# Squaring the hidden state on GpSimd instead of ScalarE in the recurrent stage of a hybrid encoder layer

## The chip, the cores and the metric

One core of one Trainium2 chip runs the whole kernel. The metric is the device time of one execution in microseconds (us). Three executions of the kernel before took 1047.79, 1048.75 and 1050.83 us; the median is 1048.75 us. The engines are named as in the profile: PE is TensorE, ACT is ScalarE, DVE is VectorE, POOL is GpSimd, SP issues the DMAs.

## What is computed

One layer of a streaming encoder for 1024 prompt rows and 64 sample rows, held together in tiles of 1092 columns. A normalised input is projected by one large matrix. Group A goes through a short convolution and a gated linear recurrence (RG-LRU) over eight blocks of 128 channels, group B through an indexer, a selection of the best keys per query and attention. Each group is normalised over its channels, gated, and both go through the output projection. The part that matters here:

```
r  = sigmoid(u_block @ w_r + b_r);  gi = sigmoid(u_block @ w_i + b_i)
a  = exp(-8 * r * softplus(-lam));  mult = sqrt(1 - a*a)
h  = scan over t:  h[t] = a[t] * h[t-1] + mult[t] * gi[t] * u[t]
ya = rms_norm(h, g_a) * silu(za)      # needs, per position, the sum of h*h over all 1024 channels
```

## The kernel before, in words

Every engine has its own queue, written out by hand, and runs it strictly in order; semaphores join the queues. fp32 products are made from three matmuls of parts (high times high, high times low, low times high), so each weight tile is first copied to a rounded high part by ACT (`w_hi`, L1208) and then POOL subtracts it to get the low part (`w_lo`, L1008).

The recurrent (LRU) stage has eight steps, one for each block of 128 channels, the first seven in a loop. They are pipelined: while DVE finishes step i, PE projects the inputs of step i+1. Step by step:

- PE projects the za tile of this step (24 times three matmuls), then the xa tile of the next, then does the gate matmuls (`conv_hi`, `conv_lo` against `gw_hi`, `gw_lo`), for which it waits for POOL's `conv_lo` (L1051), and then a small product for the output gate (L1742).
- ACT splits the weights (L1208), reads the projections (L1224), computes the gates with Sigmoid (L1226), Tanh (L1378), Exp (L1379) and a Square of the decay into `mult` (L1383), starts the next convolution (L1346), takes the Sqrt (L1387), waits for DVE's other taps and rounds the convolution to `conv_hi` (L1351). Then it waits for DVE's scan and squares `hidden` into `mult` (L1392). Only after that comes the next step with its `w_hi`.
- DVE runs one round of the selection over four score tiles (MAX8 and MATCH_REPLACE8, L2145 and L2149, work that belongs to group B), then `mult` (L2179), two small copies and three taps of the next convolution (L2168 to L2171), the product with the gate (L2188), the scan into `hidden` (L2193), a small copy to `lasts` (L2195), the product `y_a` (L2198), and then two more selection rounds.
- POOL's queue in one step is: `gate_i` (L1056), `gw_lo` (L1047), one `w_lo` (L1008), `conv_lo` (L1051), the sum `hsq += mult` (L1061, with `mult` holding hidden*hidden), another `w_lo`.

The semaphore `lru` counts DVE's writes: `i * 7 + 6` says that the scan of step i is done. `hsq_step` counts two per step: the square, then the sum. The next step's ACT square of the decay (L1383) and DVE's scan wait for `i * 2 + 1`, the sum of the step before. SP's `store_ya` waits for `y_a`, its `load_values` after the last step waits for `hsq_step` 17.

After the LRU stage PE projects the z_b tiles, DVE ends the selection, the keys and values are split, and the attention passes run in an order planned in advance. The last step of the LRU stage (i = 7) is outside the loop; in it the round of the convolution is left out, so ACT goes from the Sqrt to the square and then to the weights of the z_b tiles.

Of the kernel before, what the change touches and what calls it, by code (L numbers as in the profile page):

```python
# [24 lines left out]
ACT = mybir.ActivationFunctionType  # L25
# [327 lines left out]
def build(nc, a):  # L353
    def sem(name):
        return nc.alloc_semaphore(name)
# [99 lines left out]
    mult = z.take("mult", [P, TP], F32)  # L455
    hidden = z.take("hidden", [P, TP], F32)
# [151 lines left out]
    lru = sem("lru")  # L608
    hsq_step = sem("hsq_step")
# [81 lines left out]
    with block:  # L691
# [304 lines left out]
        def _(pool):  # L996
# [60 lines left out]

            def square_hidden(i):

                pool.wait_ge(hsq_step, i * 2 + 2)  # L1060
                pool.tensor_tensor(hsq[:, :], hsq[:, :], mult[:, :], ALU.add).then_inc(hsq_step, 1)  # L1061

# [5 lines left out]
            with pool.Fori(0, 7) as i:  # L1068
                gate_conv(i)
                split_gates(i + 1)  # L1070
                split_w(i * 2 + (J_LRU + 5), (J_LRU + 1) % 2)
                split_conv(i + 1)
                square_hidden(i)
                split_w(i * 2 + (J_LRU + 6), J_LRU % 2)
# [17 lines left out]
            scale_zb(0)  # L1092
            split_w(J_ZB + 3, (J_ZB + 3) % 2)
            square_hidden(7)
            for m in range(1, KT - 1):
                scale_zb(m)
# [27 lines left out]
            for kind, n in PLAN["POOL"]:  # L1124
# [10 lines left out]
                elif kind == "gate":  # L1135
                    i, g = PASSES[n]
# [22 lines left out]
        def _(act):  # L1159
# [42 lines left out]
            def split_w(slot, loads, s_before=None, width=P):  # L1202


                act.wait_ge(w_landed[slot], loads * 16)
                if s_before is not None:
                    act.wait_ge(set_ready, s_before)
                nc.scalar.activation(w_hi[:, slot, :, 0:width], w_raw[:, slot, :, 0:width], ACT.Copy).then_inc(w_hi_done, 1)  # L1208
# [7 lines left out]
            def read_set(s, dst, func, m=P, bias=None, cols=all_cols):  # L1216

                for c in range(NCH):
                    act.wait_ge(set_ready, s * 3 + (c + 1))
                    b = 3 * (read_set.parity) + c  # L1220
                    d = dst[0:m, cols(c)]
                    src = ps[0:m, b, 0:cols(c).stop - cols(c).start]
                    if bias is None:
                        x = nc.scalar.activation(d, src, func)  # L1224
                    else:
                        x = nc.scalar.activation(d, src, func, bias=bias)  # L1226
                    x.then_inc(set_read, 1)
                read_set.parity = 1 - read_set.parity
# [89 lines left out]
            def take_cols(dst, i):  # L1318
                return nc.scalar.activation(dst[:, :].unsqueeze(2), vec[:, :].rearrange(
                    "p (v b) -> p v b", b=KT)[:, :, bass.ds(i, 1)], ACT.Copy)  # L1320
# [4 lines left out]
            def gcol(v):  # L1325
                return gate_cols_now[:, v // 8:v // 8 + 1]

            def read_xa(i, s):

                take_cols(conv_cols, i).then_inc(conv_cols_done, 1)  # L1330
                act.wait_ge(taps, i * 3 + 1)
                read_set(s, padded[:, 3:3 + TP], ACT.Copy)
                act.wait_ge(set_read, s * 3 + 3)
                act.wait_ge(conv_cols_done, i + 1)
                nc.scalar.activation(padded[:, S0:S0 + 3], conv_cols[:, V_SC // 8:V_SC // 8 + 3],
                                     ACT.Copy).then_inc(pad_edge, 1)

            def first_tap(i):


                act.wait_ge(gw_in, i * 32 + 32)
                nc.scalar.activation(gw_hi[:, :, :], gw_raw[:, :, :], ACT.Copy).then_inc(gw_hi_done, 1)
                act.wait_ge(pad_edge, i + 1)
                if not isinstance(i, int) or i > 0:
                    act.wait_ge(gated_u, i)
                nc.scalar.activation(conv[:, :], padded[:, 0:TP], ACT.Identity, bias=ccol(V_CB),  # L1346
                                     scale=ccol(V_CW)).then_inc(tap0, 1)

            def round_conv(i):
                act.wait_ge(taps, i * 3 + 4)  # L1350
                nc.scalar.activation(conv_hi[:, :], conv[:, :], ACT.Copy).then_inc(conv_hi_done, 1)  # L1351
# [7 lines left out]
            def lru_step(i, last):  # L1359

                s0 = i * SETS_PER_STEP + (S_LRU + 1)
                read_set.parity = (S_LRU + 1) % 2
                split_w((J_LRU + 1) % 2, i + ((J_LRU + 3) // 2 + 1), s0 * 3 + 3)
                take_cols(gate_cols_now, i).then_inc(gate_cols_done, 1)

                act.wait_ge(lru, i * 7 + 1)
                read_set(s0, silu_z[:, :], ACT.Silu)
                if last:
                    read_zb(0, s0 + 1)
                else:  # L1370
                    read_xa(i + 1, s0 + 1)
                act.wait_ge(gate_cols_done, i + 1)
                read_set(s0 + 2, gate_r[:, :], ACT.Sigmoid, bias=gcol(V_BR))
                read_set(s0 + 3, gate_i[:, :], ACT.Sigmoid, bias=gcol(V_BI))
                split_w(J_LRU % 2, i + ((J_LRU + 4) // 2 + 1), s0 * 3 + 6)

                act.wait_ge(set_read, s0 * 3 + 9)
                nc.scalar.activation(tanh_t[:, :], gate_r[:, :], ACT.Tanh, scale=gcol(V_DECAY))  # L1378
                nc.scalar.activation(decay_t[:, :], gate_r[:, :], ACT.Exp, scale=gcol(V_DECAY + 8)).then_inc(decays, 1)  # L1379
                act.wait_ge(decays, i * 2 + 1)  # L1380

                act.wait_ge(hsq_step, i * 2 + 1)
                nc.scalar.activation(mult[:, :], decay_t[:, :], ACT.Square).then_inc(decays, 1)  # L1383
                if not last:
                    first_tap(i + 1)
                act.wait_ge(mult_sq, i + 1)
                nc.scalar.activation(mult[:, :], mult[:, :], ACT.Sqrt).then_inc(mult_done, 1)  # L1387
                if not last:
                    round_conv(i + 1)

                act.wait_ge(lru, i * 7 + 6)
                nc.scalar.activation(mult[:, :], hidden[:, :], ACT.Square).then_inc(hsq_step, 1)  # L1392

            def read_zb(m, s):

                slot = (J_ZB + m) % 2
                act.wait_ge(staged[slot], 16 * (m // 2) + 80)
                read_set(s, stage[:, slot, :], ACT.Silu)

            with act.Fori(0, 7) as i:  # L1400
                lru_step(i, False)
            lru_step(7, True)

            def split_q(p_):
# [74 lines left out]
            for kind, n in PLAN["ACT"]:  # L1479
# [9 lines left out]
                elif kind == "hi":  # L1489
                    p_, t = TURNS[n]  # L1490
                    i = PASSES[p_][0]
# [927 lines left out]
```

## Time and profile before

| | |
|---|---|
| time, median of 3 runs | 1048.75 us |
| the profiled execution | 1048.75 us, of which its span is 1047.0 us |
| mean granted TensorE clock | 0.987 |
| PE busy | 981.0 us (94%) |
| DVE busy | 805.1 us (77%) |
| ACT busy | 507.4 us (48%) |
| POOL busy | 390.2 us (37%) |

Busy times are sums over the whole span. The LRU stage lies between about 345 and 600 us. A row of the time line has the start, the duration, the engine and line, the output and inputs with their shapes, and in square brackets the idle time of the engine before it with what ended that idle time. Instructions that follow each other on one engine without a gap overlap in the rows by 0.04 to 0.1 us.

### The profile page before, as it was taken

What the parts mean: (1) busy time and instruction counts of PE and PEld (TensorE: products, weight loads), DVE (VectorE), ACT (ScalarE), POOL (GpSimd) and SP (SyncE); (2) the same over time, 40 slices, a digit from 0 to 9 for tenths busy, and PEclk for the clock granted to TensorE, in tenths of its full rate; (3) what the DMA queues carried; (4) which work ended last, traced back from release to release, by engine and by line L of the source; (5) the groups of instructions that cost most, each with busy time, mean ns of one, the idle gap of its engine ahead of it and who ended that gap; (6) DMA issues with size and microseconds to landing.
All of it is one profiled execution on the core that took longest, in us unless ns stands there. A gap on an engine that the chain in (4) does not pass through costs nothing.

```text
span 1047.0 us, 16041 instructions
## 1 busy us (share of the span) xinstructions
PE 981.0 (94%) x5626; PEld 884.5 (84%) x5626; DVE 805.1 (77%) x1529; ACT 507.4 (48%) x853; POOL 390.2 (37%) x257
## 2 busy tenths in 40 slices
PE   5989897899999999999999998999999899999995
PEld 3679765799989999999999998979888788787884
DVE  1677799999999889999999998677777436552545
ACT  4433465421122577788776523688767634121111
POOL 0123565412210343455544547256543551221220
PEclk9989999999999999999999999899999999999998
DMA  9703001123324122232232353335332454233222
GB/s 300 227 16 102 20 1 43 43 83 104 104 82 131 46 64 65 64 86 86 86 86 62 114 157 119 96 83 146 101 101 82 120 176 137 68 124 89 73 81 80
DMA packets 128277, 100.74 MB, mean 96 GB/s; under 512 B 12176, under 2 KB 119200, under 8 KB 128224
## 3 DMA queue, kind: packets, MB, share of 16 engines
q1 hardware_dynamic: 128224, 100.04, 32.3%
q8 instruction: 32, 0.52, 0.2%
q14 instruction: 21, 0.17, 0.1%
HBM read 74.04 MB, written 25.99 MB: 96 GB/s over the span
## 4 chain that ended last, share of the span: by engine, by line
PE 60%; issue 18%; POOL 9%; DVE 4%; DMA 4%; ACT 3%; SPq 1%; POOLq 0%; ACTq 0%; DVEq 0%
PE ps L674 17%; PE ps L676 17%; PE ps L675 17%; PE ps L1858 2%; DVE scores L2109 2%; POOL conv_lo L1051 2%; POOL gate_i L1056 1%; DMA q_raw<-q_scratch 1%; POOL hsq L1061 1%; DMA x_in<-in_x_prompt 1%; PE ps L1564 1%; PE ps L1579 1%; POOL gw_lo L1047 1%; POOL w_lo L1008 1%; DMA wo_raw<-in_w_out 1%
## 5 line engine op out<-in xcount | busy, mean ns | idle before, releaser
L674 PE MATMUL ps<-h_hi,w_hi 128*128 128x364 f32 (+3 forms) x984 | 321.9, 327 | 5.1 <-DVE h_lo L2048 4.1
L675 PE MATMUL ps<-h_lo,w_hi 128*128 128x364 f32 (+3 forms) x984 | 320.9, 326 | 0.0
L676 PE MATMUL ps<-h_hi,w_lo 128*128 128x364 f32 (+3 forms) x984 | 320.7, 326 | 0.0
L1008 POOL TENSOR_TENSOR w_lo<-w_raw,w_hi 128x1024 fp32r<-128x1024 f32 (+1 forms) x41 | 100.1, 2444 | 325.1 <-ACT w_hi L1208 325.1
L674 PEld LDWEIGHTS ps<-h_hi,w_hi 128*128 128x128 f32 (+1 forms) x984 | 184.9, 188 | 6.8 <-issue 4.2
L675 PEld LDWEIGHTS ps<-h_lo,w_hi 128*128 128x128 f32 (+1 forms) x984 | 184.9, 188 | 1.2
L676 PEld LDWEIGHTS ps<-h_hi,w_lo 128*128 128x128 f32 (+1 forms) x984 | 184.7, 188 | 0.7
L2149 DVE MATCH_REPLACE8 scores<-best,scores 128x512 f32<-128x512 f32 (+6 forms) x204 | 172.3, 856 | 0.0
L2145 DVE MAX8 best<-scores 128x8 f32<-128x512 f32 (+6 forms) x204 | 162.9, 859 | 1.8
L1224 ACT ACTIVATE stage<-ps 128x364 f32<-128x364 f32 (+3 forms) x66 | 28.7, 461 | 132.3 <-PE ps L676 120.1
L1118 POOL TENSOR_TENSOR y_lo<-y_raw,y_hi 128x1024 fp32r<-128x1024 f32 x16 | 39.7, 2480 | 105.5 <-ACT y_hi L1476 105.5
L1208 ACT ACTIVATE w_hi<-w_raw 128x1024 fp32r<-128x1024 f32 (+1 forms) x41 | 43.2, 1053 | 49.0 <-PE ps L676 45.3
L2109 DVE SCALAR_TENSOR_TENSOR scores<-relu,iw,scores 128x384 f32<-128x384 f32 (+3 forms) x63 | 58.5, 970 | 3.9 <-ACT relu L1263 3.3
L1476 ACT ACTIVATE y_hi<-y_raw 128x1024 fp32r<-128x1024 f32 (+1 forms) x18 | 18.2, 1011 | 76.4 <-PE ps L676 69.8
L2381 DVE SCALAR_TENSOR_TENSOR acc<-ps,rstd,acc 128x1024 f32<-128x1024 f32 x8 | 10.3, 1284 | 56.4 <-PE ps L676 56.4
L1263 ACT ACTIVATE relu<-ps 128x384 f32<-128x384 f32 (+3 forms) x72 | 36.2, 515 | 34.3 <-DVE scores L2109 18.1
L1674 PE MATMUL ps<-ik_hi,iq_parts 128*64 128x288 f32 (+4 forms) x96 | 37.6, 392 | 15.3 <-ACT relu L1263 14.8
L674 PE MATMUL ps<-woa_hi,y_hi 128*128 128x512 f32 x128 | 50.4, 394 | 0.8 <-DVE acc L2288 0.8
L674 PE MATMUL ps<-wob_hi,y_hi 128*128 128x512 f32 x128 | 50.7, 396 | 0.0
L676 PE MATMUL ps<-wob_hi,y_lo 128*128 128x512 f32 x128 | 50.6, 395 | 0.0
L675 PE MATMUL ps<-wob_lo,y_hi 128*128 128x512 f32 x128 | 50.5, 395 | 0.0
L676 PE MATMUL ps<-woa_hi,y_lo 128*128 128x512 f32 x128 | 49.9, 390 | 0.0
(272 smaller groups left out, 2050.8 us busy)
## 6 DMA issues: line engine op xcount, KB each, us to landing
w_raw<-in_w_in SPq DMA_DIRECT2D x40, 512.0 KB, 4.2
w_mod_raw<-in_w_mod SPq DMA_DIRECT2D x8, 1024.0 KB, 12.5
y_raw<-y_scratch SPq DMA_DIRECT2D x16, 512.0 KB, 4.3
wo_raw<-in_w_out SPq DMA_DIRECT2D x10, 512.0 KB, 4.8
q_scratch<-stage SPq DMA_DIRECT2D x8, 546.0 KB, 3.6
y_scratch<-y_a SPq DMA_DIRECT2D x8, 546.0 KB, 3.5
zb_scratch<-stage SPq DMA_DIRECT2D x8, 546.0 KB, 3.6
x_in<-in_x_prompt SPq DMA_DIRECT2D x8, 512.0 KB, 8.1
```

The costliest lines, as they stand in the source:

```text
L674: nc.tensor.matmul(out, w_part_hi, x_hi, start=first, stop=False)
L675: nc.tensor.matmul(out, w_part_hi, x_lo, start=False, stop=False)
L676: return nc.tensor.matmul(out, w_part_lo, x_hi, start=False, stop=last)
L1008: pool.tensor_tensor(w_lo[:, slot, :, 0:width], w_raw[:, slot, :, 0:width], f32(w_hi[:, slot, :, 0:width]), ALU.subtract).then_inc(w_lo_do ...
L1118: pool.tensor_tensor(low, y_raw[:, e % 2, :, 0:rows_], f32(y_hi[:, e % 2, :, 0:rows_]), ALU.subtract).then_inc(y_lo_done, 1)
L1208: nc.scalar.activation(w_hi[:, slot, :, 0:width], w_raw[:, slot, :, 0:width], ACT.Copy).then_inc(w_hi_done, 1)
L1224: x = nc.scalar.activation(d, src, func)
L1263: nc.scalar.activation(dst, ps[0:rows_, 6 + u % 2, 0:n], ACT.Relu).then_inc(relu_done, 1)
L1674: nc.tensor.matmul(out, iq_parts[:, h, t0:t0 + rows_], ik_hi[:, k0:k0 + n], start=True, stop=False)
L2109: x = V.scalar_tensor_tensor(out, relu[0:rows_, v % 3, 0:n], iw[0:rows_, i, h:h + 1], out, ALU.mult, ALU.add)
L2145: V.max(w[i][1], w[i][0]).then_inc(select, 1)
L2149: V.match_replace(w[i][0], w[i][1], w[i][0], TAKEN).then_inc(select, 1)
```

## The change

The Square of `hidden` leaves ACT's queue, with the wait for the scan in front of it. POOL's queue gets the wait and the product hidden*hidden, directly in front of the sum that it already made. All eight steps are changed, since both queues use the same functions for the loop and the last step.

```diff
             def square_hidden(i):
 
+                pool.wait_ge(lru, i * 7 + 6)
+                pool.tensor_tensor(mult[:, :], hidden[:, :], hidden[:, :], ALU.mult).then_inc(hsq_step, 1)
                 pool.wait_ge(hsq_step, i * 2 + 2)
                 pool.tensor_tensor(hsq[:, :], hsq[:, :], mult[:, :], ALU.add).then_inc(hsq_step, 1)
 
@@ in lru_step of the scalar engine
                 if not last:
                     round_conv(i + 1)
-
-                act.wait_ge(lru, i * 7 + 6)
-                nc.scalar.activation(mult[:, :], hidden[:, :], ACT.Square).then_inc(hsq_step, 1)
```

## Rows read from the trace of the kernel before

**Rows 1.** Time line of PE, first gate matmul of steps 1, 6 and 7.

```profile
393.55 0.43 PE L674 MATMUL ps<-conv_hi,gw_hi 128*128 128x364 f32 x1 [1.33 <-POOL conv_lo L1051]
...
541.17 0.43 PE L674 MATMUL ps<-conv_hi,gw_hi 128*128 128x364 f32 x1 [0.49 <-POOL conv_lo L1051]
...
570.03 0.33 PE L674 MATMUL ps<-conv_hi,gw_hi 128*128 128x364 f32 x1
```

**Rows 2.** Time line of DVE: scans of steps 0, 1 and 6, one mult.

```profile
382.51 2.43 DVE L2193 TENSOR_TENSOR_SCAN hidden<-decay_t,mult 128x1092 f32<-128x1092 f32 x1
...
403.82 1.56 DVE L2179 SCALAR_TENSOR_TENSOR mult<-mult,tanh_t 128x1092 f32<-128x1092 f32 x1
...
411.68 2.43 DVE L2193 TENSOR_TENSOR_SCAN hidden<-decay_t,mult 128x1092 f32<-128x1092 f32 x1
...
559.68 2.43 DVE L2193 TENSOR_TENSOR_SCAN hidden<-decay_t,mult 128x1092 f32<-128x1092 f32 x1
```

**Rows 3.** Time line of ACT at the end of step 2.

```profile
439.69 1.12 ACT L1351 ACTIVATE conv_hi<-conv 128x1092 fp32r<-128x1092 f32 x1 [2.35 <-DVE conv L2171]
444.03 1.12 ACT L1392 ACTIVATE mult<-hidden 128x1092 f32<-128x1092 f32 x1 [3.21 <-DVE hidden L2193]
445.16 1.28 ACT L1208 ACT_TABLE_LOAD   x1
446.46 1.06 ACT L1208 ACTIVATE w_hi<-w_raw 128x1024 fp32r<-128x1024 f32 x1
```

**Rows 4.** Time line of DVE at the end of step 2.

```profile
441.56 2.43 DVE L2193 TENSOR_TENSOR_SCAN hidden<-decay_t,mult 128x1092 f32<-128x1092 f32 x1
444.13 0.17 DVE L2195 COPY lasts<-hidden 128x2 f32 x1
444.37 1.36 DVE L2198 SCALAR_TENSOR_TENSOR y_a<-hidden,vec,silu_z 128x1092 f32<-128x1092 f32 x1
```

**Rows 5.** Time line of POOL, pieces of steps 1 and 2.

```profile
403.49 0.74 POOL L1047 TENSOR_TENSOR gw_lo<-gw_raw,gw_hi 128x256 fp32r<-128x256 f32 x1
...
433.62 1.64 POOL L1047 TENSOR_TENSOR gw_lo<-gw_raw,gw_hi 128x256 fp32r<-128x256 f32 x1
447.60 2.42 POOL L1008 TENSOR_TENSOR w_lo<-w_raw,w_hi 128x1024 fp32r<-128x1024 f32 x1 [12.34 <-ACT w_hi L1208]
449.96 2.54 POOL L1051 TENSOR_TENSOR conv_lo<-conv,conv_hi 128x1092 fp32r<-128x1092 f32 x1
...
457.78 2.42 POOL L1008 TENSOR_TENSOR w_lo<-w_raw,w_hi 128x1024 fp32r<-128x1024 f32 x1 [2.77 <-ACT w_hi L1208]
```

**Rows 6.** The sum on POOL, all steps: duration ns min/median/max, first and last start.

```profile
L1061 POOL TENSOR_TENSOR hsq<-hsq,mult x8: 2542/2554/2569, 393.4 to 593.9; 128x1092 f32<-128x1092 f32 x8
```

**Rows 7.** Time line: DVE and POOL instructions that overlap.

```profile
343.30 2.40 POOL L1008 TENSOR_TENSOR w_lo<-w_raw,w_hi 128x1024 fp32r<-128x1024 f32 x1
...
343.76 1.97 DVE L2168 COPY lasts<-padded 128x3 f32<-128x3 f32 x1 [3.01 <-ACT conv L1346]
...
433.27 1.39 DVE L2179 SCALAR_TENSOR_TENSOR mult<-mult,tanh_t 128x1092 f32<-128x1092 f32 x1 [0.19 <-ACT mult L1383]
...
580.82 2.02 POOL L1080 TENSOR_TENSOR stage<-stage,vec 128x1092 f32<-128x1092 f32 x1
...
580.99 3.00 DVE L2179 SCALAR_TENSOR_TENSOR mult<-mult,tanh_t 128x1092 f32<-128x1092 f32 x1
```

**Rows 8.** Time line of the index stage: DVE against two POOL instructions.

```profile
160.62 3.12 DVE L2109 SCALAR_TENSOR_TENSOR scores<-relu,iw,scores 128x384 f32<-128x384 f32 x1
...
160.94 2.38 POOL L1008 TENSOR_TENSOR w_lo<-w_raw,w_hi 128x1024 fp32r<-128x1024 f32 x1
163.28 0.98 POOL L1035 TENSOR_TENSOR relu_pool<-relu_pool,iw 64x288 f32<-64x288 f32 x1
```

**Rows 9.** Time line of DVE and PE at the way into attention.

```profile
645.30 1.83 DVE L2239 TENSOR_TENSOR k_lo<-k_raw,k_hi 128x1600 fp32r<-128x1600 f32 x1 [3.69 <-ACT k_hi L1452]
...
655.71 0.66 PE L674 MATMUL ps<-k_hi,q_hi 128*128 128x384 f32 x1 [5.86 <-POOL q_lo L1088]
```

## The prediction

> **What bounds the kernel now.** I read the page first (PE is busy for most of the span, so a loss counts where PE waits), then the waits between 390 and 600 us, and then the time lines of PE, DVE, ACT and POOL there. What to see in them is a loop through all four engines. The scan of step 6 starts 177.17 us after that of step 0 [rows 2], so a step takes 29.53 us. PE alone needs less: between the gate matmuls of steps 6 and 7, where the second waits for nothing, lie 28.86 us [rows 1]. In most other steps PE waits for POOL's conv_lo, 1.33 us in step 1 and 0.49 us in step 6. Why conv_lo is late stands in [rows 3]: ACT has conv_hi ready at 440.81, idles 3.21 us for the scan, squares, loads a table, and only then makes w_hi (446.46), after which POOL does w_lo (447.60) and conv_lo (449.96) [rows 5], and PE starts.
>
> DVE has hardly any slack itself. From the scan of step 0 to that of step 1 are 29.17 us [rows 2], and in them DVE waits for no other engine. Its mult took 1.56 us there; without POOL in the way such an instruction takes about 1.28 us (the one of 433.27 shows 1.39 with 0.1 us of POOL work at its front [rows 7]). So DVE's own step is 29.17 - 0.28 = 28.89 us, only 0.64 us under the step of the whole loop. Whatever lengthens DVE's step by more than that sets the pace.
>
> **What the change removes.** From ACT, per step, 3.21 us of idle time and 1.12 us of square: 445.16 - 440.83 = 4.33 us. The table load stays, as it stands in front of the loop's first w_hi. So w_hi starts at 442.13 instead of 446.46 and POOL can have w_lo at about 443.27. ACT's freed time itself is worth nothing, as it waits for PE and DVE later in the step; the earlier w_lo is the point.
>
> **What it adds.** To POOL, per step, one two-input product of 128x1092. The kernel has no such product on POOL; the sum of the same shape takes 2.55 us [rows 6], the cheapest neighbour is the 2.02 us with a broadcast operand [rows 7], so 2.0 to 2.6, and I take 2.55, since both operands are full tiles. It stands behind conv_lo, so it delays neither w_lo nor conv_lo. Behind it are the sum and the second w_lo. Before, that w_lo had 2.77 us of idle time in front [rows 5], and conv_lo now comes earlier, so it is covered. The added wait for the scan costs nothing in the loop: the scan is over when conv_lo begins. In the last step scale_zb and z_b's w_lo are queued around it; those have idle POOL time in front of them, and SP's load_values comes some 6 us later, with its w_raw loads behind it, which have about as much slack.
>
> **What it moves, and this decides.** POOL's w_lo moves from a place where DVE runs the selection (MAX8 and MATCH_REPLACE8, which keep their durations beside POOL) onto DVE's scan, COPY and y_a [rows 4]. The trace shows that POOL and some DVE instructions exclude each other [rows 7]: the COPY of three columns (the like one of [rows 4] takes 0.17 us) lasts 1.97 us and ends 0.03 us after the w_lo beside it; the mult of 580.99 lasts 3.00 us and ends 1.15 us after POOL's 2.02 us. It works the other way too: gw_lo, 0.74 us alone, lasts 1.64 us when it starts inside a DVE mult, and ends 0.60 us after it [rows 5, 7]. Whoever runs finishes, the other stands still.
>
> The Trainium skill states the same in "SBUF — State Buffer", section "SBUF: two separate sides": the port pair that VectorE and GpSimd share is an exclusive lock, held for a whole instruction, and a VectorE instruction needs it in a two-port mode or with two SBUF inputs. The trace agrees (1.97 us for a COPY that is else below 0.2); by that rule the scan, with two SBUF inputs, would hold POOL off as well, and the sum is the one below.
>
> No row shows a scan beside POOL. It reads two SBUF tensors as mult does, so I take it to behave as mult. Then, in step 2's times: w_lo is asked for at 443.27, inside the scan, and waits to its end, 443.99. It ends 2.41 - 0.08 = 2.33 us later, at 446.32 (a blocked POOL instruction ends by 0.02 to 0.14 us less than its duration after DVE's; the middle). COPY (444.13) waits for that and ends at 446.34; y_a follows and ends at 446.34 - 0.08 + 1.36 = 447.62 instead of 445.73. DVE loses 1.89 us per step. Bounds from rows: nothing, if nothing collides; 1.24 if the scan does not hold POOL off (w_lo ends at 445.67, y_a at 446.97); 4.34 if conv_lo, queued right behind w_lo, gets in before y_a.
>
> **The sum.** DVE's step becomes 28.89 + 1.89 = 30.78 us, more than before by 1.25. The scan of step 6 starts at 382.51 + 6 x 30.78 = 567.19, 7.51 us later than 559.68. PE's gate matmul of step 7 then starts at 567.19 + 2.43 (scan) + 2.33 (w_lo) + 1.30 (y_a) + 2.45 (conv_lo) + 0.13 = 575.83, against 570.03: 5.8 us late. From there PE runs without a gap through the z_b tiles, and the way into attention (v_lo, key load, k_hi, q_lo, and the first logits at 655.71 [rows 9]) hangs on PE, so it keeps 5.8. DVE comes out of the stage 7.51 us late, minus 1.6 (the blocked mult of 580.99, since POOL's stage product now comes before it), plus 1.9 for the last scan: 7.8. Its 3.69 us wait for k_hi [rows 9] and the 5.8 of that chain cover this. Attention and output are untouched. Net about +5.8; as parts of the last steps are uncertain by half a us each way I take 5.5. The profiled execution took 1048.75 us, which is also the median: 1054.3 us, 0.5% slower.
>
> **The rivals.** (a) conv_lo overtakes y_a in each step. When w_lo ends, the COPY goes first, being short; conv_lo starts 0.04 us before w_lo's end and may be waiting when the COPY releases. Against it: in [rows 8] DVE waited behind w_lo and then ran before the next POOL instruction (0.98 us, where the shortest of its shape takes 0.66). For it: the same row, 3.12 us for an instruction that takes 0.61 elsewhere, shows that DVE had waited behind another POOL instruction already and w_lo still went in first. The price: DVE's step 28.89 + 4.34 = 33.23, scan 6 at 581.9 (+22.2), PE's gate matmul at about 589.2 (+19.2), DVE +24.9 against a cover of 22.9, so +21: 1070 us. If it happens in half of the steps, about 1062.
>
> (b) The scan does not hold POOL off. DVE's step is 30.13, scan 6 at 563.3 (+3.6), the gate matmul at 571.3: +1.3, 1050 us, no change to be measured.
>
> (c) Faster: the collision costs DVE less than some 0.5 us per step, because w_lo falls elsewhere, say if ACT is later by 3 us for a reason that I don't see, or COPY and y_a slip in ahead of w_lo. Then PE is no longer held by conv_lo: its gate matmul of step 1 is ready 1.33 us earlier, at 392.22, and six steps of 28.86 end at 565.4, 4.6 us before 570.03: 1044.1 us. For it speaks that w_lo is 4.3 us earlier; against it that y_a starts 1.1 us after w_lo is ready, inside its 2.4 us. The decision point is a DVE step of 29.5 us.
>
> **How the numbers follow.** Forecast case 0.45, its own range 1051 to 1058 (d from 1.6 to 2.1 us over seven steps); (a) wholly or partly 0.28; (b) 0.12; (c) 0.15. A difference of 0.3%, 3.1 us, is what a measurement can tell from no change. Faster: case (c), less its small end: 0.14. Same: (b) with the small ends of (c) and the forecast: 0.15. Slower: 0.71. The range leaves out (c) and the top of (a): 1047 to 1070.
>
> **What would show it.** Right: y_a ends about 3.6 us after the scan's end instead of 1.7, COPY L2195 lasts about 2 us instead of 0.17, w_lo beside the scan lasts over 3 us instead of 2.4, scans are 30.8 us apart, ACT's wait for hidden is gone and its waits for DVE's taps (L2171) grow, PE waits for conv_lo some 1.9 us in each step, and after 660 us every row is shifted by one amount. Steps of 33 us with y_a behind conv_lo speak for (a), w_lo lasting 2.4 us from inside the scan for (b). Steps under 29.5 us with PE not waiting for conv_lo would make it wrong, as would a DVE that comes to k_lo later than k_hi.

## The result, and the profile after

The changed kernel is slower by 2.2%.

| | before | after |
|---|---|---|
| median | 1048.72 us (1047.79 to 1050.83) | 1072.11 us (1071.50 to 1072.96) |
| ratio | | 1.0224, 95% interval 1.0207 to 1.0241 |
| profiled execution, its span | 1048.75, 1047.0 us | 1067.36, 1065.3 us |
| scan of step 0 to scan of step 6 | 177.17 us | 198.00 us |
| PE busy / DVE busy | 981.0 / 805.1 us | 990.0 / 834.0 us |

The forecast was 1054.3 us with a range up to 1070: the time is above it, and the case that came about is rival (a). The profiled execution of after is 4.75 us below its median and isn't among the four executions behind it, and neither is one of 1073.79 us. Its scan of step 0 started 2.5 us earlier than that of before, in a stretch that the change doesn't touch. So the two traces are best compared from that scan to the end of the span. Before that is 1047.0 - 382.5 = 664.5 us, after 1065.3 - 380.0 = 685.3 us: 20.8 us more. The six steps between the scans give 198.00 - 177.17 = 20.8 us. That the two are equal is in part chance: where attention begins the lag is 19.7 us, and 1.6 us come in later, at a fall of the granted clock that is shown in the last section. So the loop makes nearly all of the loss. The changed kernel run once more beside the experiments took 1071.78 us against 1050.93, ratio 1.0206 (1.0181 to 1.0232), a difference of 20.85 us.

> The changed kernel once more, beside the others on one chip: 1067 to 1074 us, scans 33.0 us apart, 2.0 to 2.4% above the kernel before.

The page of after, busy shares and the chain that ended last:

```profile
PE 990.0 (93%) x5626; PEld 895.1 (84%) x5626; DVE 834.0 (78%) x1529; ACT 497.8 (47%) x845; POOL 413.2 (39%) x265
...
PE 56%; DVE 23%; issue 12%; ACT 3%; DMA 3%; SPq 1%; POOL 1%; DVEq 1%; ACTq 0%
```

DVE has 23% of the chain, where the page of before gives it 4%. DVE's time line in after, with the rows that answer to [rows 2, 4, 9]:

```profile
380.00 2.43 DVE L2192 TENSOR_TENSOR_SCAN hidden<-decay_t,mult 128x1092 f32<-128x1092 f32 x1
...
446.00 2.43 DVE L2192 TENSOR_TENSOR_SCAN hidden<-decay_t,mult 128x1092 f32<-128x1092 f32 x1
...
448.57 2.08 DVE L2194 COPY lasts<-hidden 128x2 f32 x1
450.57 3.70 DVE L2197 SCALAR_TENSOR_TENSOR y_a<-hidden,vec,silu_z 128x1092 f32<-128x1092 f32 x1
...
578.00 2.43 DVE L2192 TENSOR_TENSOR_SCAN hidden<-decay_t,mult 128x1092 f32<-128x1092 f32 x1
...
607.62 4.32 DVE L2192 TENSOR_TENSOR_SCAN hidden<-decay_t,mult 128x1092 f32<-128x1092 f32 x1
...
665.89 1.81 DVE L2238 TENSOR_TENSOR k_lo<-k_raw,k_hi 128x1600 fp32r<-128x1600 f32 x1
```

POOL in after, answering to [rows 5]:

```profile
447.71 2.91 POOL L1008 TENSOR_TENSOR w_lo<-w_raw,w_hi 128x1024 fp32r<-128x1024 f32 x1 [11.27 <-ACT w_hi L1210]
450.59 2.52 POOL L1051 TENSOR_TENSOR conv_lo<-conv,conv_hi 128x1092 fp32r<-128x1092 f32 x1
453.08 3.05 POOL L1061 TENSOR_TENSOR mult<-hidden 128x1092 f32<-128x1092 f32 x1
456.21 2.56 POOL L1063 TENSOR_TENSOR hsq<-hsq,mult 128x1092 f32<-128x1092 f32 x1
...
606.88 2.77 POOL L1008 TENSOR_TENSOR w_lo<-w_raw,w_hi 128x1024 fp32r<-128x1024 f32 x1 [6.18 <-ACT w_hi L1210]
```

Put the two on one clock that starts with the scan of step 2 (446.00). The scan runs to 2.43. w_lo is asked for at 1.71, stands still behind the scan and ends at 4.62. COPY, asked for at 2.57, ends at 4.65, with w_lo. Now y_a and conv_lo both want to start, at 4.57 and 4.59, and conv_lo goes first: it ends at 7.11 after its plain 2.52 us, and y_a ends at 8.27, 3.70 us long. The product, queued at 7.08, ends at 10.13, 1.86 us behind y_a, so it had stood behind y_a. The order is scan, w_lo, COPY, conv_lo, y_a, product: DVE and POOL in turn. Before, y_a ended 445.73 - 441.56 = 4.17 us after the scan's start [rows 4], now 8.27: DVE loses 4.10 us per step, and 28.89 + 4.10 = 32.99 us is the step of after to within 0.01 (198.00 / 6 = 33.00).

All eight steps, duration in ns min/median/max, first and last start:

```profile
L2192 DVE TENSOR_TENSOR_SCAN hidden<-decay_t,mult x8: 2432/2432/4319, 380.0 to 607.6; 128x1092 f32<-128x1092 f32 x8
L2194 DVE COPY lasts<-hidden x8: 170/2076/2080, 382.6 to 612.0; 128x2 f32 x7, 128x2 f32<-128x2 f32 x1
L2197 DVE SCALAR_TENSOR_TENSOR y_a<-hidden,vec,silu_z x8: 3126/3694/3715, 384.6 to 612.1; 128x1092 f32<-128x1092 f32 x8
L1061 POOL TENSOR_TENSOR mult<-hidden x8: 2007/3054/3060, 387.1 to 612.0; 128x1092 f32<-128x1092 f32 x8
```

The order is the same in all seven loop steps. In step 7, behind the loop, w_lo (606.88) comes before the scan and the scan takes 4.32 us. The product alone, as the minimum shows, takes 2.01 us.

ACT in after, end of step 2, answering to [rows 3]:

```profile
445.28 1.28 ACT L1210 ACT_TABLE_LOAD   x1
446.57 1.06 ACT L1210 ACTIVATE w_hi<-w_raw 128x1024 fp32r<-128x1024 f32 x1
...
454.37 1.28 ACT L1226 ACT_TABLE_LOAD   x1 [6.61 <-DVE y_a L2197]
455.66 1.21 ACT L1226 ACTIVATE silu_z<-ps 128x364 f32<-128x364 f32 x3
```

The wait for `hidden` is gone, as the change says. Another has grown in its place: ACT may not overwrite `silu_z` until y_a of the step before has read it, and it idles 6.61 us for that. PE's gate matmuls, answering to [rows 1, 9]:

```profile
423.18 0.67 PE L674 MATMUL ps<-conv_hi,gw_hi 128*128 128x364 f32 x1 [3.98 <-ACT silu_z L1226]
...
456.19 0.43 PE L674 MATMUL ps<-conv_hi,gw_hi 128*128 128x364 f32 x1 [1.42 <-ACT silu_z L1226]
...
489.18 0.43 PE L674 MATMUL ps<-conv_hi,gw_hi 128*128 128x364 f32 x1 [3.98 <-ACT silu_z L1226]
...
586.83 0.43 PE L674 MATMUL ps<-conv_hi,gw_hi 128*128 128x364 f32 x1 [1.11 <-ACT silu_z L1226]
...
672.92 0.66 PE L674 MATMUL ps<-k_hi,q_hi 128*128 128x384 f32 x1 [6.12 <-POOL q_lo L1090]
```

PE waits for ACT's read of silu_z, which frees the space in PSUM that the gate matmul writes, and not for conv_lo: conv_lo is ready at 453.11, silu_z only from 455.66 on. Over the loop PE is busy for 183.09 us of those between 400 and 600, where it had 197.41 before, and in the list of waits between 390 and 620 us its matmuls wait for silu_z, 17.4 us in seven times.

### The profile page after: what moved, and what is told of

It reads as the page before. It is cut to its first block, busy times and chain, and to the rows that moved or that the text cites. A ratio compares the mean times of both kernels' runs of the same rounds, so it can differ in the third digit from the quotient of the medians.

```text
span 1065.3 us, 16041 instructions
## 1 busy us (share of the span) xinstructions
PE 990.0 (93%) x5626; PEld 895.1 (84%) x5626; DVE 834.0 (78%) x1529; ACT 497.8 (47%) x845; POOL 413.2 (39%) x265
## 4 chain that ended last, share of the span: by engine, by line
PE 56%; DVE 23%; issue 12%; ACT 3%; DMA 3%; SPq 1%; POOL 1%; DVEq 1%; ACTq 0%
PE ps L674 16%; PE ps L676 15%; PE ps L675 15%; DVE scores L2148 6%; DVE best L2144 4%; PE ps L1857 3%; DVE y_a L2197 3%; DVE hidden L2192 2%; DVE conv L2170 2%; DVE scores L2108 1%; DMA q_raw<-q_scratch 1%; DMA x_in<-in_x_prompt 1%; DVE mult L2187 1%; PE ps L1563 1%; PE ps L1673 1%
## 5 line engine op out<-in xcount | busy, mean ns | idle before, releaser
L1008 POOL TENSOR_TENSOR w_lo<-w_raw,w_hi 128x1024 fp32r<-128x1024 f32 (+1 forms) x41 | 106.0, 2586 | 316.2 <-ACT w_hi L1210 316.2
L675 PE MATMUL ps<-woa_lo,y_hi 128*128 128x512 f32 x128 | 49.8, 389 | 0.0
```

What stands on the lines that cost most here:

```text
L675: nc.tensor.matmul(out, w_part_hi, x_lo, start=False, stop=False)
L1008: pool.tensor_tensor(w_lo[:, slot, :, 0:width], w_raw[:, slot, :, 0:width], f32(w_hi[:, slot, :, 0:width]), ALU.subtract).then_inc(w_lo_do ...
```

## The experiments

All times are medians. "Seven steps" is the time from the scan of step 0 to the scan of step 7 in the profiled execution, from the rows of that kernel by tile; before has 382.5 to 586.9. The kernel before took 1048.72 us beside after, but 1050.93 to 1051.72 us beside the experiments. The times in the expectations were worked out from the lower figure, so ratios and steps are the better comparison.

| kernel | us | before beside it | ratio (95%) | seven steps |
|---|---|---|---|---|
| before, beside after | 1048.72 | | | 204.4 |
| after | 1072.11 | 1048.72 | 1.0224 (1.0207 to 1.0241) | 227.6 |
| 1 w_lo waits for y_a | 1049.13 | 1051.43 | 0.9963 (0.9950 to 0.9977) | 199.9 |
| 2 ACT keeps the wait for the scan | 1048.61 | 1051.43 | 0.9972 (0.9962 to 0.9983) | 202.3 |
| 3 conv_lo waits for y_a | 1058.00 | 1051.43 | 1.0061 (1.0047 to 1.0076) | 211.1 |
| 4 y_a before COPY | 1075.97 | 1051.43 | 1.0219 (1.0198 to 1.0240) | 227.0 |
| 5 square on ACT, behind w_hi | 1073.00 | 1050.93 | 1.0204 (1.0180 to 1.0228) | 227.7 |
| 6 COPY behind the selection | 1056.72 | 1050.93 | 1.0062 (1.0037 to 1.0086) | 214.0 |
| 7 y_a before COPY, silu_z released by y_a | 1070.91 | 1051.72 | 1.0175 (1.0144 to 1.0205) | 226.8 |
| 8 square on ACT behind w_hi, w_lo waits for y_a | 1045.98 | 1050.93 | 0.9958 (0.9940 to 0.9975) | 199.8 |

**1. The collision taken away.** The changed kernel, with POOL's w_lo behind y_a:

```diff
+                pool.wait_ge(lru, i * 7 + 8)
                 split_w(...)
```

> The changed kernel, and in the loop POOL waits for y_a of the step before it starts w_lo, so w_lo and conv_lo meet no two-input instruction of DVE. If the collision of w_lo and conv_lo with COPY and y_a is the whole cause: COPY L2194 lasts 0.17 us, y_a 1.36 us, scans 28.9 us apart, PE waits for conv_lo at most a few tenths; 1044 us, 0.4% faster than the kernel before, 28 us faster than the change. Rival (the added product on POOL, or something else of the change, is the cost): scans stay well above 29.5 us apart and the time above 1055 us.

DVE in this kernel:

```profile
443.63 2.43 DVE L2193 TENSOR_TENSOR_SCAN hidden<-decay_t,mult 128x1092 f32<-128x1092 f32 x1
446.21 0.17 DVE L2195 COPY lasts<-hidden 128x2 f32 x1
446.44 1.35 DVE L2198 SCALAR_TENSOR_TENSOR y_a<-hidden,vec,silu_z 128x1092 f32<-128x1092 f32 x1
```

COPY and y_a are back at 0.17 and 1.35 us, and the seven steps take 199.9 us instead of 227.6, with the product still on POOL. A wait *added* to POOL turned a kernel 2.2% slower than before into one 0.4% faster than before: PE is busy for 200.00 of the 200 us between 400 and 600. In the last step, where I added no wait, COPY (2.19 us) and y_a (3.18 us) still collide.

**2. The time of w_hi alone.** The changed kernel, ACT's wait for the scan left where it was, its square not:

```diff
                     round_conv(i + 1)
+                act.wait_ge(lru, i * 7 + 6)
```

> The changed kernel with ACT's wait for the scan kept, only the square itself moved to POOL. w_lo then starts 1.1 us earlier than before the change instead of 4.3, after y_a has ended. If the collision is the cause: y_a 1.36 to 1.5 us, scans 28.9 to 29.0 us apart, conv_lo 1.1 us earlier in each step, 1045 us (1044 to 1047). Rival (the square on POOL costs time by itself): near 1060 us or more, with y_a short all the same.

POOL in this kernel, where y_a ends at 448.03:

```profile
449.18 2.41 POOL L1008 TENSOR_TENSOR w_lo<-w_raw,w_hi 128x1024 fp32r<-128x1024 f32 x1 [11.55 <-ACT w_hi L1210]
```

w_lo is back behind y_a (1.35 us long, the COPY 0.17), and with the square on POOL the kernel is 0.3% faster than before. So the part "square from ACT to POOL" is worth a little, and the part "ACT no longer waits for the scan" costs it all.

**3. The forecast's own order.** The changed kernel, with conv_lo behind y_a:

```diff
+                pool.wait_ge(lru, i * 7 + 8)
                 split_conv(i + 1)
```

> The changed kernel with conv_lo held back until y_a is done, so that the forecast order (w_lo, COPY, y_a, conv_lo) is forced. If the order was the step that failed and the prices were right: COPY 2.07 us, y_a 1.36 us, scans 30.8 us apart, PE waits for conv_lo 1.9 us in each step, 1054 us (1052 to 1057). Rival (the prices were wrong too, the order is only part of it): scans over 31.5 us apart and 1060 us or more.

DVE, then PE in this kernel:

```profile
446.76 2.43 DVE L2193 TENSOR_TENSOR_SCAN hidden<-decay_t,mult 128x1092 f32<-128x1092 f32 x1
449.33 2.07 DVE L2195 COPY lasts<-hidden 128x2 f32 x1
451.31 1.34 DVE L2198 SCALAR_TENSOR_TENSOR y_a<-hidden,vec,silu_z 128x1092 f32<-128x1092 f32 x1
```

```profile
455.38 0.43 PE L674 MATMUL ps<-conv_hi,gw_hi 128*128 128x364 f32 x1 [1.62 <-ACT silu_z L1227]
```

y_a ends at 452.65, 5.89 us after the scan's start (before 4.17, forecast 6.06): DVE loses 1.72 us per step where I had written 1.89. The kernel is 6.6 us slower than before; my sum for this order gave 5.8 and I took 5.5. The price of the forecast case was sound to about 1 us, though 1058.00 us lies above the 1052 to 1057 that I expected. Only its order did not come about by itself. One detail missed here too: between 390 and 620 us PE waits for silu_z four times (6.6 us) and for conv_lo only twice (2.5 us).

**4. Which instruction of DVE gets the turn.** The changed kernel, with COPY and y_a exchanged:

```diff
-                V.tensor_copy(lasts[...], hidden[...]).then_inc(lru, 1)
                 dve.wait_ge(ya_out, i * 16 + 1)
                 V.scalar_tensor_tensor(y_a[...], ...).then_inc(lru, 1)
+                V.tensor_copy(lasts[...], hidden[...]).then_inc(lru, 1)
```

> The changed kernel with DVE's COPY to lasts placed behind y_a. If whoever is already waiting goes in when the other engine's instruction ends: y_a is first after w_lo (lasts 3.2 us from the scan's end), conv_lo then goes in before COPY, and COPY lasts about 2.6 us; scans stay 33 us apart, but y_a ends 2.5 us earlier, so ACT's silu_z and PE are released earlier: 1068 to 1072 us. Rival (it is the COPY's shortness that lets conv_lo in, with y_a first DVE keeps its turn): COPY 0.2 us, scans 30.8 us apart, 1054 us.

DVE, then POOL:

```profile
450.35 2.43 DVE L2192 TENSOR_TENSOR_SCAN hidden<-decay_t,mult 128x1092 f32<-128x1092 f32 x1
453.03 3.10 DVE L2195 SCALAR_TENSOR_TENSOR y_a<-hidden,vec,silu_z 128x1092 f32<-128x1092 f32 x1 [0.25 <-DVE hidden L2192]
456.05 2.50 DVE L2196 COPY lasts<-hidden 128x2 f32 x1
```

```profile
452.06 2.92 POOL L1008 TENSOR_TENSOR w_lo<-w_raw,w_hi 128x1024 fp32r<-128x1024 f32 x1 [11.26 <-ACT w_hi L1210]
454.93 3.59 POOL L1051 TENSOR_TENSOR conv_lo<-conv,conv_hi 128x1092 fp32r<-128x1092 f32 x1
458.48 2.00 POOL L1061 TENSOR_TENSOR mult<-hidden 128x1092 f32<-128x1092 f32 x1
```

Now y_a gets in ahead of conv_lo, although it is the same y_a and the same conv_lo as in after, and the COPY pays behind conv_lo. The turns are scan, w_lo, y_a, conv_lo, COPY, product. DVE's two instructions end at 458.55, 8.20 us after the scan's start, as in after (8.27), and nothing is won. By these two kernels it counts how many DVE instructions stand between the scan and the selection while POOL has work queued, not in which order the short and the long one come. I had expected of this edit that it would release silu_z earlier and take 1068 to 1072 us. It took 1075.97 us, and silu_z came no earlier: the last count of `lru`, for which ACT waits, was now the COPY's.

**5. Is it the product on POOL?** The kernel before, the square kept on ACT and only moved behind the next step's w_hi, so that w_hi is early and POOL has no product. `split_za(i)` is the split that stood at the head of step i; that of step 0 now runs ahead of the loop:

```diff
             def lru_step(i, last):
...
-                split_w((J_LRU + 1) % 2, i + ((J_LRU + 3) // 2 + 1), s0 * 3 + 3)
...
                     round_conv(i + 1)
+                    split_za(i + 1)
 
                 act.wait_ge(lru, i * 7 + 6)
                 nc.scalar.activation(mult[:, :], hidden[:, :], ACT.Square).then_inc(hsq_step, 1)
```

> The kernel before with the square still on ACT, but behind the w_hi of the next step: POOL gets no added product, yet w_lo is released as early as in the change. If the early w_lo and the order it leads to are the cause: COPY 2.07 us, conv_lo in before y_a, y_a 3.7 us or a little less, scans 33 us apart, 1070 us (1067 to 1074). Rival (the product added on POOL carries part of the cost, y_a waits for it too): scans at most 31 us apart and the time under 1060 us.

```profile
L2199 DVE COPY lasts<-hidden x8: 169/2081/2089, 390.2 to 617.8; 128x2 f32 x7, 128x2 f32<-128x2 f32 x1
L2202 DVE SCALAR_TENSOR_TENSOR y_a<-hidden,vec,silu_z x8: 1347/3694/3716, 392.2 to 617.9; 128x1092 f32<-128x1092 f32 x8
```

The same 2.08 and 3.69 us, the same 227.7 us, and a ratio of 1.0204 where the changed kernel has 1.0206 beside it. The product has no part in the loss.

**6. One DVE instruction fewer in the crowd.** The changed kernel, in the seven loop steps the COPY to `lasts` moved behind the two late selection rounds:

```diff
-                V.tensor_copy(lasts[...], hidden[...]).then_inc(lru, 1)
                 dve.wait_ge(ya_out, i * 16 + 1)
-                V.scalar_tensor_tensor(y_a[...], ...).then_inc(lru, 1)
+                V.scalar_tensor_tensor(y_a[...], ...).then_inc(lru, 2)
                 for tiles in LATE: select_round(...)
+                V.tensor_copy(lasts[...], hidden[...])
```

> The changed kernel with the COPY to lasts, in the seven steps of the loop, placed behind the two late selection rounds, away from POOL's w_lo and conv_lo. If the two engines take turns and COPY used up DVE's turn: y_a is the one that waits behind w_lo, goes in before conv_lo (y_a 3.1 us, conv_lo 3.6 us), scans 30.6 to 30.8 us apart, 1056 us (1053 to 1059). Rival (POOL keeps the port when its instructions follow each other without a gap, whatever waits): y_a above 5 us, scans 33 us apart, 1070 us or more.

```profile
444.87 2.43 DVE L2192 TENSOR_TENSOR_SCAN hidden<-decay_t,mult 128x1092 f32<-128x1092 f32 x1
447.55 3.09 DVE L2198 SCALAR_TENSOR_TENSOR y_a<-hidden,vec,silu_z 128x1092 f32<-128x1092 f32 x1 [0.25 <-DVE hidden L2192]
450.57 1.22 DVE L2144 MAX8 best<-scores 128x8 f32<-128x1024 f32 x1
```

Moving an instruction that takes 0.17 us when left alone gives back 227.6 - 214.0 = 13.6 us of the seven steps. y_a ends 5.77 us after the scan's start, and the selection, which POOL doesn't disturb, follows at once while conv_lo runs.

**7. Does DVE set the step, or PE behind silu_z?** As in 4, in the seven loop steps, but y_a alone releases silu_z:

```diff
+                V.scalar_tensor_tensor(y_a[...], ...).then_inc(lru, 2)
+                V.tensor_copy(lasts[...], hidden[...])
```

> The changed kernel with y_a directly behind the scan in the seven loop steps; y_a now counts lru up by two, so that ACT's read of silu_z waits for y_a alone, and the COPY to lasts stands behind y_a and releases nobody. DVE's own work between scan and selection is the same as before: some 3.1 us for y_a and 2.5 us for the COPY, as in the kernel with y_a ahead of the COPY, 5.6 us in all. What differs is that the silu_z that PE's gate matmul needs is released about 2.5 us earlier. Theory (DVE's queue sets the step of 33.0 us, and PE's waits for silu_z follow from DVE): steps of 32.9 to 33.0 us, 1071 to 1073 us, ratio to the kernel before 1.02, while PE's waits in front of the gate matmul shrink from 4.0 us to 1.5 us or less. Rival (the chain y_a, silu_z, PE's gate matmul sets the step and DVE waits on it elsewhere): steps shorter by 1.5 to 2.5 us, so 30.5 to 31.5 us, and 1057 to 1062 us.

```profile
L2192 DVE TENSOR_TENSOR_SCAN hidden<-decay_t,mult x8: 2432/2432/4317, 383.0 to 609.8; 128x1092 f32<-128x1092 f32 x8
```

```profile
424.20 0.43 PE L674 MATMUL ps<-conv_hi,gw_hi 128*128 128x364 f32 x1 [2.77 <-POOL conv_lo L1051]
457.07 0.43 PE L674 MATMUL ps<-conv_hi,gw_hi 128*128 128x364 f32 x1 [2.31 <-POOL conv_lo L1051]
489.94 0.43 PE L674 MATMUL ps<-conv_hi,gw_hi 128*128 128x364 f32 x1 [3.86 <-POOL conv_lo L1051]
```

In step 2 the scan starts at 448.81, so PE's gate matmul comes 8.26 us behind it, where after has 456.19 - 446.00 = 10.19. PE was let go 1.9 us earlier in the step, and the step stayed at 32.87 us (424.20 to 457.07): DVE sets it. The part of my expectation that PE's waits would shrink was wrong by its own logic. PE has about 28.9 us of work in a step that DVE makes 33 us long, so it must wait some 4 us, for whatever is last.

**8. A version that beats both.** 5 together with 1: square on ACT behind w_hi, w_lo behind y_a. It leaves POOL without the product.

> The kernel before with the square on ACT behind the next w_hi, and POOL's w_lo held back until y_a is done. No collision and no added product on POOL. If only the place of w_lo counts and it matters little who squares: the same as the run with the square on POOL and the same wait, scans 28.9 us apart, 0.3 to 0.5% faster than the kernel before. Rival (moving the square to POOL brought something of its own): no faster than the kernel before.

```profile
446.52 2.40 POOL L1008 TENSOR_TENSOR w_lo<-w_raw,w_hi 128x1024 fp32r<-128x1024 f32 x1 [11.97 <-DVE y_a L2203]
```

1045.98 us, 0.4% under before: w_hi is ready early, w_lo starts as soon as y_a is out of the way, and PE is busy for all of 400 to 600 us. That a version between 1 and 8 is the better one can't be said; both intervals overlap.

## Why the prediction was wrong

- **ACT releases w_lo 4.33 us earlier: right.** w_lo was forecast 443.27 - 441.56 = 1.71 us after the scan's start; it came 447.71 - 446.00 = 1.71 us after it.
- **The scan holds POOL off: right, and both ways.** w_lo inside the scan takes 2.91 us instead of 2.42, and in the last step the scan behind w_lo takes 4.32 instead of 2.43. Rival (b) is out.
- **w_lo, then COPY, which ends with it: right.** Forecast 4.78 us after the scan's start, measured 4.65.
- **"y_a follows": this step failed.** The forecast let both DVE instructions pass behind w_lo, so that y_a would end 6.06 us after the scan's start and DVE lose 1.89 us per step. Measured, conv_lo went in ahead of y_a, y_a ended 8.27 us after the scan's start, and DVE lost 4.10 us: the COPY was DVE's turn, and conv_lo, by then waiting (450.59), had the next. I had this as rival (a), priced it, and gave it 0.28. The row I held against it [rows 8] was misread: there POOL finished w_lo, DVE took one instruction, then POOL the next. That is one alternation, and the COPY uses up just that one. No row that I had shows two DVE instructions passing a waiting POOL instruction, and the forecast needed that in each of seven steps. "In half of the steps" did not come about either: all seven took the same order.
- **The row that I noted in favour of (a) speaks against strict turns.** DVE's row of [rows 8] begins at 160.62, and this POOL instruction runs at that time:

```profile
160.18 0.81 POOL L1037 TENSOR_TENSOR scores<-scores,relu_pool 64x288 f32<-64x288 f32 x1
```

It ends at 160.99, and w_lo (160.94) then takes its plain 2.38 us while DVE waits. POOL had two turns in a row. The same place in after looks the same, with DVE 3.10 us long. DVE's row had begun 0.37 us before POOL's first instruction ended; in the loop of experiments 4, 6 and 7 it was 1.9 us, and there DVE got its turn. Whether that is the reason is open.
- **The price of (a): right in its parts.** DVE's step 33.23 forecast, 33.00 measured. The gate matmul of step 7 was forecast 19.2 us late; counted from the scan of step 0 it is (586.83 - 380.00) - (570.03 - 382.51) = 19.3 us late. The first logits [rows 9] are (672.92 - 380.00) - (655.71 - 382.51) = 19.7 us late, and the end of the span 20.8; (a) said 21. That last agreement holds some luck, as the step from 19.7 to 20.8 comes from the clock in attention, which (a) left out. DVE comes to k_lo at 665.89 with no wait, as (a) had it. The median of 1072.11 lies 2 us above (a)'s 1070, so a range that stopped at exactly the rival's figure left no room for it; the repetition, with 20.85 us between the medians, lies on (a)'s 21.
- **DVE's own step of 28.89 us: right.** With the collision gone (experiment 1) the scans of steps 1 and 6 start at 414.73 and 559.24, 28.90 us per step, and PE doesn't wait. Rival (c)'s mechanism is real there: 1049.13 against 1051.43 us, a gain of 2.3 where its sum gave 4.6. The loop gives 204.4 - 199.9 = 4.5. About half a microsecond of it is lost around k_lo, which there meets POOL (5.16 us instead of 1.83), and 1.6 us at a fall of the granted clock in attention (last section).
- **The product: 2.01 us alone, not 2.55, and costs nothing: right in effect.** Experiment 5 has the same loss without it. The prediction's remark that the kernel had no two-input product of 128x1092 on POOL was wrong: `gate_i` (L1056) is one, of two different tiles, with a mean of 2.57 us in experiment 2.
- **PE waits for conv_lo: missed.** It waits for silu_z, up to 3.98 us. I had not followed who waits for y_a: ACT's overwrite of silu_z, behind it the read that frees the gate's PSUM. It didn't decide here (experiment 7).

The Trainium skill, in "SBUF — State Buffer", section "Who interferes with whom", says that the order of issue and not the shape of an operation decides who blocks. The trace agrees that the shape doesn't decide: in after the COPY comes first and pays 2.08 - 0.17 = 1.91 us, and y_a second, 3.70 - 1.36 = 2.34; with the two exchanged y_a pays 1.74 and the COPY 2.33, by their places and not by what they are. For the order of issue it agrees only loosely: by the starts of the rows y_a (4.57) was ahead of conv_lo (4.59), and conv_lo went first.

What stays open is what gives the turn. In most rows the other side is also the one that has waited longer. In the last step of experiment 4 it isn't, by the starts of the rows:

```profile
611.50 4.32 DVE L2192 TENSOR_TENSOR_SCAN hidden<-decay_t,mult 128x1092 f32<-128x1092 f32 x1
615.86 3.20 DVE L2195 SCALAR_TENSOR_TENSOR y_a<-hidden,vec,silu_z 128x1092 f32<-128x1092 f32 x1
```

```profile
615.91 2.01 POOL L1061 TENSOR_TENSOR mult<-hidden 128x1092 f32<-128x1092 f32 x1 [2.37 <-DVE hidden L2192]
```

Both waited for the scan, which was DVE's turn. y_a's row begins 0.05 us earlier, but the product ran its plain 2.01 us and y_a stood still. That speaks for the other side's turn, yet 0.05 us is no more than rows of one engine overlap, so it doesn't settle it, and [rows 8] shows that POOL can have two turns in a row.

## What to carry to other kernels

When work on POOL moves in time, lay its new place over DVE's instructions one by one and, as a first estimate, give turns to the two engines alternately, as the loop steps here took them; the cost is counted in turns, each as long as the POOL instruction, however short the DVE instruction is. Then a two-element copy can cost 2 us, and the cure is to place what POOL doesn't disturb (here MAX8 and MATCH_REPLACE8) beside POOL's burst, or to hold POOL back with a wait. A wait that goes from one engine's queue may have been what kept two others apart: before removing it, ask what it separates.

## What the runs showed of the hardware that I had not expected

**Alternation**, as above, and how steady it is in the loop: in after, in its repetition and in the kernels of 4, 5 and 7 the durations of COPY and of y_a in the seven loop steps lie within 0.06 us of each other, so not one of these steps took another order. And a COPY of two columns, reading one tile, is held off for the whole of a POOL instruction (2.50 us instead of 0.17 in experiment 4).

**A product of a tile with itself is cheaper on POOL.** 128x1092 squared takes 2.00 us (458.48 in experiment 4), the sum of two such tiles 2.55 [rows 6], and the product of two different tiles, `gate_i`, 2.57, so it isn't the multiplication that is cheaper. The Trainium skill, "GPSIMD Engine Reference", section "2.1 Instruction dispatch", gives about 2.5 cycles per element as the floor of a two-input operation; with that page's 1.2 GHz this would be an estimate of 2.28 us for 1092 elements. The measured 2.00 us lies under it, and here the measurement decides: with both inputs the same tile it took less than that floor.

**The granted clock behind PE's waits.** Windows of after, with PE's busy time and, behind the engines, the granted clock:

```profile
421.00:423.00 2.00, 0.00 (x0) 0.00 (x0) 2.00 (x4) 1.63 (x2) 2.00 (x1) 0.77 0.39 151
423.00:425.00 2.00, 1.82 (x6) 1.82 (x7) 1.96 (x6) 2.00 (x7) 1.92 (x2) 0.50 0.93 229
425.00:427.00 2.00, 2.00 (x9) 2.00 (x8) 1.96 (x4) 1.86 (x4) 0.75 (x1) 0.50 1.14 322
427.00:429.00 2.00, 2.00 (x10) 2.00 (x9) 2.00 (x4) 2.00 (x5) 0.00 (x0) 0.53 0.69 168
429.00:431.00 2.00, 2.00 (x20) 2.00 (x19) 1.96 (x6) 2.00 (x4) 0.37 (x1) 1.00 0.00 0
```

After the wait of 3.98 us the clock is at its lower level (0.50, 1.2 GHz) until about 429, and PE gets through 9 or 10 matmuls in 2 us instead of 20. After the wait of 1.42 us at 456 it stays at 1.00 (2.4 GHz). This explains the unequal waits in a step of constant length: from 423.18 to 456.19 are 33.01 us, of them 28.86 of work at full clock [rows 1], 1.42 of waiting and so 2.7 us lost to the clock; from 456.19 to 489.18 are 32.99 us, 28.86 and 3.98, and next to nothing is lost. In the loop the clock takes its loss out of time in which PE would have waited, so it costs nothing there. Behind the loop it does. In attention, between 785 and 790 us, after has 0.73 and between 790 and 795 us 0.93, experiment 1 has 0.71 between 770 and 775 us, and before keeps 1.00 all the way from 735 to 815 us. POOL's tenth and eleventh `y_b` lie on both sides of it. Counted from the scan of step 0, the tenth comes 19.45 us later in after than in before and the eleventh 21.09; in experiment 1 they come 3.83 and 2.19 us earlier than in before. By this comparison the fall costs 1.6 us in each of the two.
